# A two-expert router's matrix passes recut: 96 places per expert in column lanes, streamed weights, a 17th pass and row tables per choice

## What was changed

- An expert has 96 places instead of 128. Places 0 to 63 (`WIDE`) and 64 to 95 (`NARROW`) are worked apart. The turned rows are now the stationary operand, 64 or 32 columns of the array, and the weights stream by. The narrow part goes to four lanes of 32 columns (gate and up of a quarter of the 512 hidden columns each, 256 streamed columns), the wide part to two lanes of 64 (512 streamed columns). Each lane writes its own partitions of one bank.
- The hidden values come out with rows as partitions, so PE turns them back: one transpose for the narrow part, two for the wide part, each behind VectorE's product and ahead of a VectorE copy into `hidT`. The down multiplications have the same two forms.
- The expert with the most rows gets a 17th pass for its places from 96 on; its weights are loaded again, under a number that SyncE reads from `topu`. The dense branch is taken if any other expert has over 96 rows or this one over 192.
- A partition of the gate and up weights holds 8 rows that follow each other in DRAM (`(p k)` in place of `(k p)`), 16 KB in one piece for each matrix; the gathered rows are turned with a column step of 8 to match.
- Results go to `y_slots` in six DMAs (two of 64 x 512, four of 32 x 256 values) in place of one.
- Ranks and counts come from six bf16 multiplications that share one bank. The one-hot tables are made per choice (first and second expert of a row), 5 tiles by 96 places, and contracted with a table of 17 pairs of row numbers. Computations that only the combine step needs stand behind the indices.

```diff
-CAP = 128
-SCRATCH = {"x_kept": (N, D), "x1_rows": (N, D), "y_slots": (NE * CAP, D)}
+CAP = 96
+NP = NE + 1
+SCRATCH = {"x_kept": (N, D), "x1_rows": (N, D), "y_slots": (NP * CAP, D)}
...
-        hsl, hid = e(2, CAP), e(NF, CAP)
+        hsl, hid, hidT = e(384), e(384), e(384)
+        WIDE, NARROW = slice(0, 256), slice(256, 384)
...
-                wg, wu, wd = wexp[p_]
-                for w, name in ((wg, "we_gate"), (wu, "we_up")):
-                    sp.dma_start(w, dr[name][0, bass.ds(e_, 1)].rearrange("a (k p) c -> p (a k) c", p=128)).then_inc(wgu_loaded[p_], 16)
+                wgu, wd = wexp[p_]
+                for g_, name in enumerate(("we_gate", "we_up")):
+                    sp.dma_start(wgu[:, g_], dr[name][0, bass.ds(e_, 1)].rearrange("a (p k) c -> p (a k) c", k=KD)).then_inc(wgu_loaded[p_], 16)
                 return lambda: sp.dma_start(wd, dr["we_down"][0, bass.ds(e_, 1)].rearrange("a (k p) c -> p (a k) c", p=128)).then_inc(wd_loaded[p_], 16)
...
             sp.wait_ge(q_["sample_written"], 4)
+            top = sp.value_load(topu[0:1, 0:1], min_val=0, max_val=NE - 1)
+            sp.wait_ge(q_["hidden"], 2 * NE - 2)
+            down = expert_w(top, 0)
+            sp.wait_ge(q_["down"], NE)
+            down()
             over = sp.value_load(flagu[0:1, 0:1], min_val=0, max_val=1)
...
-            for e_ in range(NE + 1):
+            for e_ in range(NP):
...
+                pool.indirect_dma_start(out=xs[e_ % 2][0:CAP], out_offset=None, in_=dr["x1_rows"], in_offset=bass.IndirectOffsetOnAxis(ap=idxu[0:CAP, e_:e_ + 1], axis=0)).then_inc(xs_loaded[e_ % 2], 16)
+            pool.wait_ge(q_["y_stored"], 96 * NP + 16)
...
-                    ins = act.copy(xsT[p_][:, 4 * q:4 * q + 4, :], bank[6 + q].rearrange("p (k c) -> p k c", k=4))
+                    ins = act.copy(xsT[p_][:, 4 * q:4 * q + 4, :], bank[6 + q].rearrange("p (k c) -> p k c", k=4)[:, :, 0:CAP])
...
+            def expert(it, p_, last=False):
+                e_ = 2 * it + p_
+                A, B = bank[2 * p_], bank[2 * p_ + 1]
+                for hf, (dst, src) in enumerate(((hsl[:, NARROW], B[:, 0:128]), (hsl[:, WIDE], A[:, 0:256]))):
+                    act.wait_ge(q_["hidden"], 2 * e_ + hf + 1)
+                    act.wait_ge(q_["hid_ready"], 2 * e_ + hf + 1)
+                    act.activation(dst, src, ACT.Silu).then_inc(q_["hid_silu"], 1)
+                if not last:
+                    xs_copy(e_ + 1, 1 - p_)
...
+                act.copy(ysb[:, 0:512], bank[4][:, :])
+                act.copy(ysb[:, 512:768], bank[5][:, 0:256]).then_inc(q_["y_slots_ready"], 1)
+                act.wait_ge(q_["y_slots_ready"], e_ + 2)
+                slots = dr["y_slots"].rearrange("(e c) d -> e c d", c=CAP)[bass.ds(e_, 1)].rearrange("a c d -> (a c) d")
+                for r in range(2):
+                    act.dma_start(slots[0:64, 512 * r:512 * r + 512], ysb[64 * r:64 * r + 64, 0:512]).then_inc(q_["y_stored"], 16)
+                for r in range(4):
+                    act.dma_start(slots[64:96, 256 * r:256 * r + 256], ysb[Q(r), 512:768]).then_inc(q_["y_stored"], 16)
+
             with act.Fori(0, NE // 2) as it:
                 for p_ in range(2):
-
-                    for hf in range(2):
-                        act.wait_ge(q_["hidden"], 4 * it + 2 * p_ + hf + 1)
-                        act.wait_ge(q_["hid_ready"], 4 * it + 2 * p_ + hf + 1)
-                        act.activation(hsl, bank[2 * p_ + hf][:, 0:256].rearrange("p (f c) -> p f c", f=2), ACT.Silu).then_inc(q_["hid_silu"], 1)
-                    xs_copy(2 * it + p_ + 1, 1 - p_)
-                    act.wait_ge(q_["down"], 2 * it + p_ + 2)
-                    act.wait_ge(q_["y_stored"], 32 * it + 16 * p_ + 16)
-                    act.copy(ysb[0][:, 0:512], bank[4][:, :])
-                    act.copy(ysb[0][:, 512:1024], bank[5][:, :]).then_inc(q_["y_slots_ready"], 1)
-                    act.wait_ge(q_["y_slots_ready"], 2 * it + p_ + 2)
-                    act.dma_start(dr["y_slots"].rearrange("(e c) d -> e c d", c=CAP)[bass.ds(2 * it + p_, 1)].rearrange("a c d -> (a c) d"), ysb[0]).then_inc(q_["y_stored"], 16)
+                    expert(it, p_)
+            expert(NE // 2, 0, True)
...
-            link(dve.tensor_reduce(flagf, bank[5][:, TILES * NE:TILES * NE + NE], AX.X, ALU.max))
+            total = bank[5][:, TILES * NE:TILES * NE + NE]
+            link(dve.tensor_reduce(flagf, total, AX.X, ALU.max))
+            link(dve.tensor_scalar(fullest, total, flagf, None, ALU.is_ge))
+            link(dve.tensor_tensor(fullest, fullest, downcount, ALU.mult))
+            link(dve.tensor_reduce(topf, fullest, AX.X, ALU.max))
...
+            dve.tensor_copy(rkx[:, :, 0:NE], rk)
+            dve.tensor_copy(held[:, :, 0:NE], s01)
+            link(dve.tensor_tensor(t80a, s01, of_fullest, ALU.mult))
+            link(dve.tensor_tensor(t80b, t80a, rk, ALU.mult))
+            dve.tensor_reduce(held[:, :, NE], t80a, AX.X, ALU.max)
...
+            link(dve.scalar_tensor_tensor(out=inb, in0=rkx, scalar=CAP - 0.5, in1=held, op0=ALU.is_lt, op1=ALU.mult))
+            link(dve.scalar_tensor_tensor(out=inb[:, :, NE], in0=rkx[:, :, NE], scalar=-0.5, in1=inb[:, :, NE], op0=ALU.is_ge, op1=ALU.mult))
...
+            link(dve.tensor_tensor(pick1, slx, wide(slotA, NP), ALU.is_equal))
+            link(dve.tensor_tensor(pick1, pick1, inb, ALU.mult))
+            link(dve.tensor_tensor(pick2, inb, pick1, ALU.subtract))
+            for c_, pick in enumerate((pick1, pick2)):
+                link(dve.tensor_tensor(slx, rkx, pick, ALU.mult))
+                link(dve.tensor_reduce(place[c_], slx, AX.X, ALU.max))
+                dve.tensor_tensor(ids[c_], pick.unsqueeze(3).to_broadcast([128, TILES, NP, 2]), tokid.unsqueeze(2).to_broadcast([128, TILES, NP, 2]), ALU.mult)
+                dve.tensor_tensor(onehot[c_], places.unsqueeze(1).to_broadcast([128, TILES, CAP]), wide(place[c_], CAP), ALU.is_equal).then_inc(q_["onehot"], 1)
...
+            iv = bank[6][0:CAP, 0:2 * NP].rearrange("p (e c) -> p e c", c=2)
+            link(dve.tensor_scalar(idxf[0:CAP], iv[:, :, 1], 128.0, None, ALU.mult))
+            dve.tensor_tensor(idxu[0:CAP], idxf[0:CAP], iv[:, :, 0], ALU.add).then_inc(q_["routing"], 1)
...
-            link(dve.tensor_tensor(t80a, rk, slot0.unsqueeze(1).to_broadcast([128, TILES, NE]), ALU.add))
...
-                if i >= 3:
-                    dve.wait_ge(q_["onehot_used"], i - 2)
-                dve.tensor_tensor(onehot[i % 3], places.unsqueeze(1).to_broadcast([128, NE, CAP]), ranks[:, i, :].unsqueeze(2).to_broadcast([128, NE, CAP]), ALU.is_equal).then_inc(q_["onehot"], 1)
-            dve.wait_ge(q_["onehot_used"], TILES)
-            iv = bank[6][:, 0:2 * NE].rearrange("p (e c) -> p e c", c=2)
...
+
+            def expert(it, p_):
+                e_ = 2 * it + p_
+                A, B = bank[2 * p_], bank[2 * p_ + 1]
+                dve.wait_ge(q_["down"], e_ + 1)
+                for hf, (part, up) in enumerate(((NARROW, B[:, 128:256]), (WIDE, A[:, 256:512]))):
+                    dve.wait_ge(q_["hid_silu"], 2 * e_ + hf + 1)
+                    dve.tensor_tensor(hid[:, part], hsl[:, part], up, ALU.mult).then_inc(q_["hid_ready"], 1)
+                for hf, (part, turned) in enumerate(((NARROW, bank[5][:, 256:384]), (WIDE, B[:, 256:512]))):
+                    dve.wait_ge(q_["hid_turned"], 2 * e_ + hf + 1)
...
             pe.wait_ge(q_["routing"], 2)
+            pe.matmul(bank[5][:, 0:NE * (TILES + 1)], before, chosen[:, 0:TILES + 1].rearrange("p i e -> p (i e)"), start=True, stop=False, skip_group_check=True)
             for i in range(TILES):
-                for i2 in range(i + 1):
-                    pe.matmul(bank[5][:, NE * i:NE * i + NE], ones if i2 < i else tri_p[:, 0, :], s01[:, i2, :], start=i2 == 0, stop=i2 == i)
-            for i in range(TILES):
-                ins = pe.matmul(bank[5][:, NE * TILES:NE * TILES + NE], ones, s01[:, i, :], start=i == 0, stop=i == PT)
+                ins = pe.matmul(bank[5][:, NE * (i + 1):NE * (TILES + 1)].rearrange("p (t e) -> p t e", e=NE), ones, chosen[:, i].unsqueeze(1).to_broadcast([128, TILES - i, NE]), start=False, stop=i == PT, skip_group_check=True)
             ins.then_inc(q_["routed"], 1)
 
-            for i in range(TILES):
-                pe.wait_ge(q_["onehot"], i + 1)
-                for e_ in range(NE):
-                    ins = pe.matmul(bank[6][0:CAP, 2 * e_:2 * e_ + 2], onehot[i % 3][:, e_, :], tokid[:, i, :], start=i + e_ == 0, stop=i == PT, skip_group_check=True)
-                ins.then_inc(q_["onehot_used"], 1)
+            for c_ in range(2):
+                pe.wait_ge(q_["onehot"], c_ + 1)
+                for i in range(TILES):
+                    ins = pe.matmul(bank[6][0:CAP, 0:2 * NP], onehot[c_][:, i, :], ids[c_][:, i].rearrange("p e c -> p (e c)"), start=c_ + i == 0, stop=c_ == 1 and i == PT, skip_group_check=True)
+            ins.then_inc(q_["onehot_used"], 1)
...
```

(49 more changed lines are left out.)

110 lines of the change are left out of this document (56 added, 54 removed).

## The computation

```python
probs = softmax(xf @ w_router)
sel = (probs + b_router).reshape(-1, 4, 4)
g_idx = argmax(top_k(sel, 2)[0].sum(-1))
e_idx = g_idx * 4 + top_k(sel[g_idx], 2)[1]
wts = probs[e_idx] / probs[e_idx].sum(-1)
for e in range(16):
    hid = silu(xf @ wg[e]) * (xf @ wu[e])      # wg, wu: 1024 x 512
    y = y + gate[:, e:e + 1] * (hid @ wd[e])   # wd: 512 x 1024
```

## The kernel as it stood

| what | value |
|---|---|
| median of 3 runs | 1149.56 us (1144.96 to 1157.35) |
| the profiled execution | 1151.54 us, its span 1149.7 us |
| PE busy | 984.5 us, 86% of the span |
| VectorE, ScalarE, GpSimd busy | 419.0, 211.1 and 170.4 us |
| read from HBM, written to it | 146.86 and 19.20 MB |

### Profiler output for the unedited kernel

How to read it: one execution, slowest core, us unless ns; L and a number is a source line. 1 busy time by engine, 2 the same in 40 slices (tenths; PEclk the granted TensorE clock), 3 DMA queues, 4 the chain that set the end, 5 groups by cost and what they waited for, 6 DMA issues and landing times.

```text
span 1149.7 us, 15537 instructions
## 1 busy us (share of the span) xinstructions
PE 984.5 (86%) x6562; PEld 781.8 (68%) x6562; DVE 419.0 (36%) x783; ACT 211.1 (18%) x461; POOL 170.4 (15%) x267
## 2 busy tenths in 40 slices
PE   1999999999997768887998996499999999999900
PEld 1678888887675547676854446487888788788700
DVE  6533453556468554645334334600000000000057
ACT  3322122133123211111111101011111111111111
POOL 8000000002573051211210000100000000000043
PEclk9999999999997667966578995599999999999965
DMA  9132222222011111000045008568998998899051
GB/s 257 55 109 56 59 70 54 57 56 56 1 40 40 40 28 38 1 1 1 1 169 178 36 37 315 188 248 301 347 347 300 347 348 318 329 347 345 20 202 64
DMA packets 99283, 166.79 MB, mean 145 GB/s; under 512 B 15260, under 2 KB 46464, under 8 KB 99232
## 3 DMA queue, kind: packets, MB, share of 16 engines
q1 hardware_dynamic: 89524, 139.34, 35.1%
q0 software_dynamic: 5040, 18.09, 4.7%
q10 hardware_dynamic: 4668, 8.63, 2.1%
HBM read 146.86 MB, written 19.20 MB: 144 GB/s over the span
## 4 chain that ended last, share of the span: by engine, by line
PE 79%; DVE 11%; ACT 2%; issue 1%; DMA 1%; POOL 1%; POOLq 0%; ACTq 0%; DVEq 0%
PE banks L2036 20%; PE banks L1619 14%; PE banks L2050 10%; PE banks L1614 6%; PE banks L1961 6%; PE banks L2019 1%; DVE arena L1324 1%; PE banks L1623 1%; PE banks L1811 1%; PE banks L1801 1%; PE banks L1810 1%; PE banks L1977 1%; DVE arena L1470 1%; PE banks L1692 1%; PE banks L1691 1%
## 5 line engine op out<-in xcount | busy, mean ns | idle before, releaser
L2036 PEld LDWEIGHTS banks<-arena 128*128 128x128 f32 x2048 | 233.5, 194 | 8.7 <-issue 7.2
L2036 PE MATMUL banks<-arena 128*128 128x128 f32 x2048 | 233.8, 277 | 1.2 <-ACT arena L946 1.2
L1619 PE MATMUL banks<-arena 128*128 128x288 f32 x704 | 175.0, 409 | 0.7 <-ACT arena L724 0.7
L1619 PEld LDWEIGHTS banks<-arena 128*128 128x128 f32 x704 | 133.3, 191 | 37.0 <-ACT arena L724 0.8
L1506 DVE TENSOR_TENSOR arena<-arena,banks 128x256 f32<-128x256 f32 x32 | 13.5, 421 | 336.4 <-ACT arena L959 336.4
L2050 PE MATMUL banks<-arena 128*128 128x512 f32 x256 | 112.5, 592 | 0.0
L2050 PEld LDWEIGHTS banks<-arena 128*128 128x128 f32 x256 | 47.4, 190 | 53.6 <-issue 53.6
L632 POOL DMA_INDIRECT arena<-x_rows,arena x17 | 16.1, 945 | 425.7 <-PE banks L2019 296.7
L1961 PE MATMUL banks<-arena 128*128 128x512 f32 (+1 forms) x160 | 72.4, 612 | 4.6 <-ACT arena L911 4.6
L1614 PE MATMUL banks<-arena 128*128 128x128 f32 (+1 forms) x640 | 74.0, 276 | 0.0
L1614 PEld LDWEIGHTS banks<-arena 128*128 128x128 f32 (+1 forms) x640 | 71.9, 181 | 1.7
(11 more groups left out here) (456 smaller groups left out, 1361.3 us busy)
## 6 DMA issues: line engine op xcount, KB each, us to landing
arena<-we_gate SPq DMA_DIRECT2D x16, 2048.0 KB, 9.9
arena<-we_up SPq DMA_DIRECT2D x16, 2048.0 KB, 16.1
arena<-we_down SPq DMA_DIRECT2D x16, 2048.0 KB, 14.1
arena<-w_in SPq DMA_DIRECT2D x30, 512.0 KB, 4.0
y_slots<-arena ACTq DMA_DIRECT2D x16, 512.0 KB, 7.1
arena<-w_out SPq DMA_DIRECT2D x1, 4096.0 KB, 12.9
arena<-x_prompt SPq DMA_DIRECT2D x4, 512.0 KB, 8.1
x_kept<-arena SPq DMA_DIRECT2D x4, 512.0 KB, 6.2
```

The lines of the kernel that those rows point to most:

```text
L1619: ins = pe.matmul(out[:, c], w[:, k, :], xT[:, k, c], start=k == 0, stop=k == KD - 1)
L2036: ins = pe.matmul(dst[:, 256 * g_ + 128 * f2:256 * g_ + 128 * f2 + CAP], w[:, k, 128 * f:128 * f + 128], xsT[p_][:, k, :], start=k == 0, s ...
```

## A guess before measuring

PE's expert passes were taken as the bound, with DMA also near its limit. Start 731.3 plus 2.7 plus seventeen passes (297.5) ended 62.6 us earlier; less 1.5 of tail, 61.1 saved: 1089 us, range 1073 to 1100.

## Measured

The edit saved 5.4% of the run time.

The changed kernel took 1094.12 us as the median of four runs (1084.71 to 1105.48), the kernel before 1153.45 us beside it. The ratio is 0.9459 with a 95% interval of 0.9403 to 0.9514: about 62 us faster. Forecast were 1089 us and 61 us less. Some runs of either kernel came out slow, at a lower granted clock (here 0.862 in the one of 1105.48 us against 0.877 in the fastest), and the ratios and their intervals, here and in the experiments, are of the other runs alone, always against the kernel before, while the medians are of all runs.

The account below looks back on a forecast made before the run.

Parts of the forecast that it names:

- one pass: PE's work per expert: rounds 15.5, transposes 1.2, changes of lane width 0.5 and waits 0.35, together 17.5 us.
- first pass, cold: First expert pass runs partly at the lower clock, as in the kernel before: 2.7 us extra (16.96 - 14.29).
- tail: Last rows leave in six stores, not one, on ScalarE's queue ahead of the second gather: 1.5 us more.
- Two lanes as exactly free: Wide rounds: two lanes of 64 columns run side by side without loss, 0.43 us per round.
- Four lanes in one record's time: Narrow rounds: four lanes of 32 columns overlap fully, 0.215 us per round.
- its two rivals: Narrow rounds at the speed of two lanes (1177 us, chance 0.08) or a quarter dearer (1112 us, chance 0.08).
- the changes of width: PE switching between lane widths, five times per pass at 0.10 us each: 0.5 us.
- the waits: PE waiting on the wide product and the copies of turned rows: 0.35 us per pass, 2 us if nothing were covered.
- DMA is just hidden: Weight loads need 17.9 us per expert against PE's 17.5, yet would let the last pass end at 1023, before 1031.
- The head start: Weights of experts 0 and 1 present before PE starts; expert 2's issued about 744.6, the 17th's there 14.6 turns later.
- The price of meeting expert 1's weights: First gather of rows now meets loads of expert 1, giving back 3.6 us of the earlier start.
- time goes by streamed columns: Kernel before: record time follows streamed columns, 0.43 us for 512 and 0.112 us for 128, however full the array.

Follow-up runs that it names:

- The repeated lanes: Two versions of the changed kernel, narrow gate/up multiplied once more per pass, in the first lane alone or in all four: 1146.33 and 1148.15 us.
- late_down: Changed kernel with expert 1's down weights issued only when the first gather has landed: 1091.74 us, ratio 0.9418 to the kernel before.
- old_form_96: Kernel before the change, with gate and up streaming only 96 of the 128 gathered rows: median 1162.48 us of two differing runs.
- narrow_left_out_2kb: Changed kernel with narrow contraction loops cut to one step each and gate/up weights loaded in 2 KB rows: 1090.21 us, ratio 0.9472.

## Review

### Why the prediction was right

By its own steps, forecast against measured:

| step | forecast | measured |
|---|---|---|
| table to first pass | 7.6 us less (738.9 to 731.3) | 8.7 less (30.8 to 22.0) |
| one pass | 17.5 us | 17.43 |
| first pass, cold | +2.7 | +1.4 |
| start of the first to end of the last | 300.2 us | 297.7 (before 355.2) |
| tail | +1.5 | +2.0 (55.6 to 57.6) |
| sum | 61.1 less | 64.1 less |

**Lanes.** Two lanes as exactly free: right, a wide round is 7.02/16 = 0.44 us. Four lanes in one record's time (0.215): right, but this was the step with the least under it. The rows bounded a round by 0.215 and 0.43 us, and the prediction took the lower bound because two lanes had shown no loss; a choice, with 0.16 of chance left for its two rivals, and some luck in it. The repeated lanes show it. In the kernel itself a narrow round is 3.59/16 = 0.224 and 1.86/8 = 0.233 with the change of width in it.

**The small terms.** The transposes were put at 1.2 us, the changes of width at 0.5, the waits at 0.35. The eleven transposes take 1.38 us by their starts, the waits are nothing, and the stretches of rounds add up to 3.59 + 7.02 + 1.86 + 3.59 = 16.06 us where 15.5 were counted, the 0.56 being about what the changes of width were put at. So 2.05 us of small terms were forecast and 1.9 came: sizes nearly right, with a wait too many in them. ScalarE's stores were said to end before the next silu is due, 3.4 us into the pass; they end 4.5 us into it, which costs nothing.

**Transfers.** "DMA is just hidden" held, but here two sizes were off and made up for each other. The floor was put at 17.9 us and is 17.36. The head start was put too high: by its 14.6 turns gate and up of expert 2 land 0.6 of a turn, 10.7 us, behind their issue, nearly 14 us before their pass, and the last pass has 8 us to spare (1023 against 1031). In the trace of the changed kernel the issue of `we_up` to its landing, at 762.44 and at 971.63, is

```profile
arena<-we_up SPq DMA_DIRECT2D x1, 2048.0 KB, 16.8
...
arena<-we_up SPq DMA_DIRECT2D x1, 2048.0 KB, 21.2
```

and the passes that need them start at 786.08 and 995.27: 6.8 us to spare at first, 2.4 at the end. With the floor of the forecast the shortage over the run would have been 16 x (17.9 - 17.43) = 7.5 us, an estimate, about all of the head start that there was. The run with 2 KB pieces shows the same miss: a floor of 18.7 and an end 4 us late were forecast, and the measured floor of 18.33, which by that working would have cost nothing, made four passes 7.8 us late. Why the first loads take 17 us to land is not shown; the down weights, issued 6 us behind them, are in flight beside them.

**Routing.** The gather went out 11.4 us after the table's start (721.76 - 710.36), where it had taken 23.1; forecast were 11.2 us saved, measured are 11.7. The price of meeting expert 1's weights was named (3.6 us), measured (8.04 - 4.41 = 3.6 us for the first gather) and shown by late_down: 2.7 us of it can be had back.

**What was wrong.** The working said of the old form that "time goes by streamed columns, whether the other operand fills the array or not". For its 128-column records that was a coincidence: in old_form_96 records with 96 streamed columns take the same 0.11 us, as the load of 128 columns would have it. The sum did not use the sentence for such a record, but a reader who had cut the places without the lanes would have expected 57 us and got none. The cold first pass was mis-sized too: the granted clock is 0.50 for the first 2.7 us of it (732.40 to about 735.1), where in the kernel before it was that for some 5 us (738.91 to about 744), so the narrow rounds ran 4.97 for 3.59 us, and 1.4 us were lost, not 2.7. Why the clock rose sooner stays open.

### What to carry to other kernels

With few rows per expert, make the rows the stationary operand, in column lanes of 32 or 64, and stream the weights: in this kernel a round of f32 records cost one record whatever the number of lanes, and the loads of 32 and 64 columns were hidden. Before trusting a term, cut the amount of work that it claims to go by, or repeat it in one lane alone; both took one kernel here. When two engines are level, count the head start too, and read it from issue to landing, not from the bytes alone: a shortage of 0.9 us per pass showed only after seven passes, and a head start taken for 14 us was under 7.

### What the runs showed of the hardware

Sixteen f32 records of 128 x 256 in one column lane cost 3.44 us, 64 in four lanes 3.46, with all 128 partitions read in each. Records of 128 x 96 and of 128 x 128 behind a 128-column f32 load both took 0.11 us, and of 128 x 16 at half the clock 0.22. Pieces of 16 KB went as single packets, and with them 7.1 MB came per 17.36 us at 405 GB/s; with 2 KB pieces for gate and up it was 384 GB/s at a share of 1.04 (narrow_left_out_2kb), and the issue of such a load held SyncE for up to 10.1 us, where one in 16 KB pieces took 0.38. A column step of 8 in the operand of a transpose cost 0.02 us in eight. Four small stores issued in a row took ScalarE's queue 1.97 us in one place and 3.00 us in another; what makes the difference stays open.
